# A two-block layer with 64 experts: x stays in SBUF from the second output projection to the end, and the experts' weights have five places in place of six

## The edit

`SLOTS` becomes 5: the place in `x_sb` goes, and expert i uses place i % 5. `store_x` is no longer called in the second output projection, `load_x` is gone with its semaphore, and so are the three waits for x (SyncE's at the head of the experts, TensorE's and VectorE's in `Combine`). `x_sb` keeps its values from the projection to the end. Nothing else is edited; `released`, the unit that frees the place of expert 61, and the places of the last unit follow from `SLOTS`.

```diff
                     sp.dma_start(keep[i * P:(i + 1) * P, :], kt[:, i % 2, :]).then_inc(kept_stored[i % 2], 16)
-                    store_x(i)
...
-SLOTS = 6
+SLOTS = 5
...
             sp.wait_ge(idx_ready, 2)
-            sp.wait_ge(x_stored, 16 * TT)
             for i in range(SOON, SLOTS):
                 gate_up(i)
                 down(i)
...
                     experts.load_down(sp, s, pick)
-            in_x = SLOTS - 1
-            sp.wait_ge(first_used[in_x], N_EXPERTS // SLOTS)
-            sp.wait_ge(down_used[in_x], N_EXPERTS // SLOTS)
-            last.load_x(sp)
             sp.wait_ge(stored[0], (LAST + 1) // 2 * 16)
...
-    def load_x(self, sp):
-        for m in range(TT):
-            sp.dma_start(self.x_sb[:, m, :], self.x_rows[m * P:(m + 1) * P, :]).then_inc(self.x_there, 16)
-
...
     def weigh(self, pe):
-        pe.wait_ge(self.x_there, 16 * TT)
...
-        dve.wait_ge(self.x_there, 16 * TT)
         for step in self.PLAN.split():
...
-                places += [c.sb(ex, "expert_4", [P, wide])[:, :], x_sb.rearrange("p t n -> p (t n)")]
+                places += [c.sb(ex, "expert_4", [P, wide])[:, :]]
```

More of the change, by code:

```diff
@@ L3841, in _, with run_experts @@
             do(v.tensor_scalar(of_token[:, :], to_pick[:, :], 1, None, ALU.arith_shift_right))
-def run_experts(c, experts, h_rows, y_rows, of_token, to_pick, x_stored, last):
+def run_experts(c, experts, h_rows, y_rows, of_token, to_pick, last):
     nc = c.nc
@@ L4126, with __init__ @@
     PLAN = "s0 s1 n0 n1 s3 n2 s5 n3 n4 s7 n5 n6 n7"
-    def __init__(self, c, mem, x_sb, x_rows, y_rows, pairs, junk, weights, out):
+    def __init__(self, c, mem, x_sb, y_rows, pairs, junk, weights, out):
         self.c, self.x_sb, self.y_rows, self.pairs, self.junk, self.weights, self.out = c, x_sb, y_rows, pairs, junk, weights, out
-        self.x_rows = x_rows
-        self.x_there = c.sem(mem, "co_x_there")
         self.diag = c.sb(mem, "co_diagonals", [P, max(len(self.ON_PE), 1), 2, P])
@@ L4269, in build @@
         x1_stored = c.sem(ctx, "x1_stored")
-        x3_stored = c.sem(ctx, "x3_stored")
         work = ctx.enter_context(ExitStack())
@@ L4371, in build @@
         h_rows = nc.dram_tensor("h_rows", (S, D), F32, kind="Internal").ap()
-        x3_dram = nc.dram_tensor("x3_rows", (S, D), F32, kind="Internal").ap()
         second.close()
@@ L4379, in build @@
         c.awaited = c.awaited + key_offsets
-        project_norm(c, "out2", h_parts, C_OUT2, x_sb, x2_dram, io["k_ffn_norm_row"], (x3_dram, x3_stored), hT=hT_2, keep=h_rows,
+        project_norm(c, "out2", h_parts, C_OUT2, x_sb, x2_dram, io["k_ffn_norm_row"], None, hT=hT_2, keep=h_rows,
                      logits=logits)
@@ L4396, in build @@
                 y_pairs = inner[:, 0:TT * 2 * D].rearrange("p (t k n) -> p t k n", t=TT, k=2)
-                run_experts(c, experts, h_rows, y_rows, of_token, to_pick, x3_stored, Combine(c, ex, x_sb, x3_dram, y_rows, y_pairs, experts.xg, weights, out))
+                run_experts(c, experts, h_rows, y_rows, of_token, to_pick, Combine(c, ex, x_sb, y_rows, y_pairs, experts.xg, weights, out))
 def host_constants():
```

## The computation

```python
x = x + jnp.einsum("bse,ed->bsd", mixed, w_out[l])        # the second output projection
h2 = rms_norm(x, ffn_norm[l])
x = x + hierarchical_moe(h2, ...)                         # 64 experts, 2 for each token
return rms_norm(x, final_norm)
...
gate = lax.ragged_dot(xs, w_gate, group_sizes)            # w_gate, w_up: 1024 x 256 for each expert
up = lax.ragged_dot(xs, w_up, group_sizes)
y = lax.ragged_dot(jax.nn.silu(gate) * up, w_down, group_sizes)   # w_down: 256 x 1024
y = y * weights[order][:, None]
out = jnp.zeros_like(ht).at[tok].add(y)
```

## Baseline

| what | value |
|---|---|
| median of three executions | 2929.86 us (2929.61 to 2931.42) |
| the profiled execution | 2924.62 us |
| its span, first to last instruction | 2922.7 us |
| TensorE busy | 2704.4 us (93%) |
| VectorE, ScalarE, GpSimd busy | 52%, 31%, 17% |
| bytes moved | 488.85 MB, mean 167 GB/s |
| routing begins | 2323 us |
| first gate products of the experts | 2363 us |
| read of y_rows begins | 2887 us |

### Its profile

One profiled execution on the slowest core, in us unless ns is written; L12 is line 12 of the kernel. 1 busy time (PEld: TensorE's weight loads), 2 busy tenths in 40 slices (PEclk: granted clock), 3 DMA queues, 4 the chain that ended last, 5 costly groups with the idle time before them and its releaser, 6 DMA issues. The chain is left out here.

```text
span 2922.7 us, 43034 instructions
## 1 busy us (share of the span) xinstructions
PE 2704.4 (93%) x16916; PEld 2101.6 (72%) x16916; DVE 1532.9 (52%) x2427; ACT 899.3 (31%) x1857; POOL 483.5 (17%) x577
## 2 busy tenths in 40 slices
PE   7998988999999999999999998999999879888886
PEld 5876755888778788888888896877887745555543
DVE  6657487765855787666766644653443531111113
ACT  3244176333112454443343413330031211111112
POOL 1013300000001332320200005530030212111112
PEclk9999999999999999999999999999999979999999
DMA  4130120333633355596763310002203499999997
GB/s 154 45 91 22 58 97 19 100 111 114 210 134 108 108 192 167 175 350 225 247 220 68 41 32 2 2 2 72 58 4 122 193 371 420 419 420 417 414 398 287
DMA packets 186617, 488.85 MB, mean 167 GB/s; under 512 B 20520, under 2 KB 66728, under 8 KB 160816
## 3 DMA queue, kind: packets, MB, share of 16 engines
q1 hardware_dynamic: 175328, 467.58, 44.8%
q0 software_dynamic: 10512, 16.80, 1.5%
q10 hardware_dynamic: 576, 1.70, 0.1%
HBM read 420.55 MB, written 86.05 MB: 173 GB/s over the span
## 5 line engine op out<-in xcount | busy, mean ns | idle before, releaser
L502 PE MATMUL banks<-split_weights,hT_upper 128*128 128x512 f32 x1536 | 484.5, 397 | 19.8 <-DVE hT_lower L138 8.6
L502 PEld LDWEIGHTS banks<-split_weights,hT_upper 128*128 128x128 f32 x1536 | 291.9, 191 | 83.0 <-issue 18.4
L502 PE MATMUL banks<-split_weights,hT_lower 128*128 128x512 f32 x768 | 303.9, 396 | 0.0
L4108 DVE COPY ex_y<-banks 128x512 f32<-128x512 f32 x36 | 24.9, 692 | 414.8 <-PE banks L4025 414.8
L511 PE MATMUL banks<-hT_upper,split_weights 128*128 128x512 f32 x704 | 223.5, 395 | 7.6 <-DVE split_weights L138 4.4
L2296 PE MATMUL banks<-uT_lower 128*128 128x512 f32 x912 | 210.8, 389 | 0.7 <-DVE hT_spare L2040 0.7
L3996 PE MATMUL banks<-expert_inner,ex_xT 128*64 128x256 f32 (+1 forms) x1056 | 176.2, 393 | 24.5 <-DMA expert_inner<-in_w_up 9.9
L2296 PEld LDWEIGHTS banks<-uT_lower 128*128 128x128 f32 x912 | 170.9, 188 | 36.4 <-DVE hT_spare L2040 1.1
L1971 PE MATMUL banks<-hT_upper,split_weights 128*128 128x512 f32 x576 | 191.0, 393 | 4.1 <-DVE split_weights L138 4.1
L502 PEld LDWEIGHTS banks<-split_weights,hT_lower 128*128 128x128 f32 x768 | 146.9, 191 | 31.5
L511 PEld LDWEIGHTS banks<-hT_upper,split_weights 128*128 128x128 f32 x704 | 134.2, 191 | 36.6 <-DVE split_weights L138 4.5
(11 more groups left out here) (598 smaller groups left out, 5531.7 us busy)
## 6 DMA issues: line engine op xcount, KB each, us to landing
expert_inner<-in_w_gate SPq DMA_DIRECT2D x33, 1024.0 KB
expert_inner<-in_w_up SPq DMA_DIRECT2D x33, 1024.0 KB
expert_inner<-in_w_down SPq DMA_DIRECT2D x32, 1024.0 KB, 27.9
raw_weights<-in_w_in SPq DMA_DIRECT2D x28, 1024.0 KB, 6.9
hT<-in_w_down SPq DMA_DIRECT2D x44, 512.0 KB, 5.0
u_sums<-ff_scratch SPq DMA_DIRECT2D x16, 1024.0 KB, 5.4
hT_spare<-u_sums SPq DMA_DIRECT2D x32, 512.0 KB, 4.3
raw_weights<-in_w_up SPq DMA_DIRECT2D x28, 512.0 KB, 5.2
```

What stands on the lines that cost most here:

```text
L502: last = pe.matmul(bank, acts[x][:, r * KT // 2 + k, m * P:(m + 1) * P].bitcast(F32R), w[y][:, k, :].bitcast(F32R), start=(r == 0 and k == ...
L4108: nc.vector.tensor_copy(y[:, q, BANK:D], c.bank(5)).then_inc(y_dve, 1)
```

## On the chip

The kernel needs nearly the same time, 0.46% more.

The changed kernel takes **2942.19 us** (median of 5 executions, 2938.82 to 2945.57) against 2929.86 us before (2925.60 to 2931.42, 5 executions): ratio **1.0046 [1.0034, 1.0059]**, slower by 12.3 us by the medians and by 10 to 17 us by the interval. The forecast was 2942.5 us. The profiled execution took 2938.82 us with a span of 2936.8, 14.1 us more than the span of before.

A forecast was written before the change was run, and what follows sets the result against it. The prediction took the expert stage to be bound by weight transfers, its end hanging on the last up-weight landing. 7.5 + 2.5 + 2.6 = 12.6 us on the median of 2929.86 gave 2942.5 us, range 2932 to 2952.

The forecast's parts named there:

- The stage is bound by transfers, at 415 GB/s: Expert stage: weight transfers, not TensorE, set the pace; 18 units in the middle again take about 267 us.
- Traffic of x worth nothing: Dropping the store and reload of x, 4.2 MB each, gains nothing, as neither lies on the path.
- (a): Start of the experts: only expert 4 is left to issue, DMA idles until unit 0 frees its place; 7.5 us later.
- (b): End of SyncE's list: one transfer more, 184 against 183, up to and with the up weights of expert 61; 2.5 us.
- (c): Last pair: TensorE waits in one piece, 4 to 8 us, so unit 34's gate products start at a low clock; 2.6 us.
- The rest as long as before: From the end of the products after the last weight landing to the kernel's end, the time stays unchanged.
- The dry engines: Rival, 12%: with five places DMA also runs dry at the eight single units, 12 us more, 2954 us.
- the cheaper transfers: Rival, 15%: a shorter queue makes each transfer cheaper, up to 13.3 us back, 2929.2 us, not measurably slower.
- the traffic of x: Rival, 5%: x's store and reload held up weights or last y stores; dropping them gives 2922.5 us, faster.

The follow-up runs named there:

- six_no_x: The kernel before with its six places, but x neither stored after the projection nor read back at the end; 2927.15 us, ratio 1.0000.
- five_with_x: The changed kernel with five places, but x still stored and read back; 2940.07 us, ratio 1.0045 against the kernel before.
- six_late_fifth: The kernel before, with expert 5 loaded only once unit 1 has freed its places, behind gate and up of expert 6; 2932.86 us, ratio 1.0021.
- four_places: The changed kernel with four expert places in place of five; 2945.92 us, ratio 1.0055 against the kernel before.
- six_order: The kernel before with the down load of expert 58 issued behind gate and up of 61, down of 57 ahead of 60's; 2927.33 us, ratio 1.0002.
- five_warm_start: The changed kernel with six idle TensorE products ahead of unit 0 and one behind its first turn; 2938.71 us, ratio 1.0041 against the kernel before.

## Looking back

### Why the prediction was right

**The stage is bound by transfers, at 415 GB/s:** right. 18 units in 266.2 us where some 267 were expected; the shares with six, five and four places (1.01, 1.01, 1.00) say the same. Counted by landings it is 267.2 us from unit 12 to unit 30 before and 267.4 after. The Trainium skill (DMA: Bandwidth & Descriptors, Measured) has 425 GB/s for one transfer of 16 MB on a core that streams alone. The rows here, 412 to 418 with loads of 1 MiB one behind another, lie just under it.

**Traffic of x worth nothing:** right; six_no_x and five_with_x, each alone and from both sides.

**(a) 7.5 us at the head:** right in place and mechanism. The first gate issue comes at 2374.91 (near 2374 expected), and the hole lies in front of it. six_late_fifth prices it at 6.9 to 7.0 us, four_places at 7.4 to 7.7 for each place.

**(b) 2.5 us by the order:** right in size, within about 1 us. What is left of the 10.15 is 3.2 to 3.6 us with the first price of (a) and 2.4 to 2.8 with the second; one transfer was 2.8 in six_order. The place was told too narrowly: the extra transfer counts at every waiting unit from 12 on, and the last pair is only the last of them. The sum of (a) and (b), 10.0, against 10.15 to 10.46 at six units, is the strongest point. The down load of expert 61, which the prediction left out of the sum, is issued by ScalarE at 2831.60 before, 20 us ahead of the landing, and at 2854.97 after, 7 us ahead. Nothing of it is seen within the 1 us by which that landing scatters: the delay at unit 34 is that of the units before it.

**(c) 2.6 us by the clock:** the size came out (3.06) partly by luck, since its make-up was right only in part. The wait in one piece was there (7.14 us, in the upper part of 4 to 8), but the clock rose after 2.6 us, and the gates took 5.03, not 6.3: 1.36 us. The other 1.70 us are the down products of unit 34, 5.35 in place of 3.65, which the prediction didn't have. Their place shows why they can be hit. The chain of after ahead of them:

```profile
2874.66 1.04 PE banks L3982 x8
2875.76 0.45 issue
2876.21 0.39 ACT ex_silu L4064
2876.62 0.61 DVE ex_h L4097
2877.28 0.45 PE banks L4006 x2
2877.75 0.39 ACT ex_hT L4066
2878.19 5.35 PE banks L4019 x16
```

From 2875.70 to 2878.19 TensorE works for 0.45 us only, waiting for ScalarE and VectorE in turn. That is so in every version, and the table has 5.27 to 5.35 us in six of them and 3.65 in seven. So the gates cost 1.4 to 2.7 us, whenever they follow a wait in one piece, and the downs 1.7 or nothing. In five_with_x the last down products are slow as well (5.29 us in place of 3.67). Why the clock falls at the downs in one execution and not in the next stays open: each version was profiled once, and medians can't resolve a single place. The Trainium skill (TensorE: Matmul & The Clock Gate, Part 1) says that the low rate is the default and that activity releases it, with a moment that varies from run to run; the rows fit it, since two kernels with the same list there (five_warm_start and after) had 3.65 and 5.35.

**The rest as long as before:** right, 38.22 against 38.03 us behind the y store.

**The rivals.** The dry engines fell with four_places; the cheaper transfers with 266.2 us and 415 GB/s (261 us would have been it); the traffic of x with six_no_x. That the forecast is 0.3 us from the median is luck: the medians rest on executions that spread over 6 us (five of them) to 14 us (27), and a term of chance is in it.

### What to carry to other kernels

In a stage bound by transfers, a buffer less costs what the engines don't move while they wait for the first release, and nothing in the steady part as long as something is always on its way; count that hole in bytes, and ask what else could be loaded in it. Then find the one landing on which the end hangs and count the transfers that stand ahead of it in the issuing list: here each was worth about its own length, 2.5 to 3 us. Compare two versions at landings for which both wait, not at any unit: elsewhere the turns of ex_h of after stood 4.9 to 13.0 us behind those of before (units 6 to 34), because the two kernels wait at different units. A landing that comes earlier is worth its time only if the engine that waits for it doesn't pay with its clock.

### What was not expected of the hardware

In this stage the depth of the queue bought next to no rate. With six places SyncE's issues themselves were long at the end, and with five hardly one was. Before and after, a down load there:

```profile
2819.01 6.80 SPq L3606 DMA_DIRECT2D x<-in_w_down  x1
```

```profile
2841.87 0.33 SPq L3605 DMA_DIRECT2D hT<-in_w_down  x1
```

The last up weights took 33.42 us from issue to landing and 23.48 now, at 418 and 415 GB/s in the middle, and 22.49 with four places at 412. The sixth place bought a longer queue, in which each load waited longer. Why the issues were that long no run tested.

Near-equal waits gave different clocks. In the changed kernel a wait of 2.98 us was followed by slow products:

```profile
2456.32 6.58 PE L3990 MATMUL banks<-expert_inner,ex_xT 128*64 128x256 f32 x32 [2.98 <-DMA expert_inner<-in_w_up]
```

while in the kernel before one of 3.00 us was followed by fast ones, and after 7.14 us the clock was back sooner (5.03 us for the same 32 products) than after 2.98.
